# One denominator operation for two heads in both attentions of a two-layer backbone

### What is the reference?

```python
def attend(q, k, v, mask=None, sink=None):
    s = jnp.einsum('bqhgd,bkhd->bhgqk', q, k).astype(jnp.float32) * (HEAD_DIM ** -0.5)
    if mask is not None:
        s = jnp.where(mask, s, NEG)
    m = jnp.max(s, axis=-1, keepdims=True)
    if sink is not None:
        sk = sink.astype(jnp.float32)[None, :, :, None, None]
        m = jnp.maximum(m, sk)
    e = jnp.exp(s - m)
    den = jnp.sum(e, axis=-1, keepdims=True)
    if sink is not None:
        den = den + jnp.exp(sk - m)
    p = (e / den).astype(v.dtype)
    return jnp.einsum('bhgqk,bkhd->bqhgd', p, v)
```

### What was edited?

`denominators` is called once for two heads, at the D step of the odd head, waits until both heads' exponentials are there, and adds and inverts two columns at once. GpSimd's scaling stays one operation for each head, in its old place of the list, and now waits for the pair's reciprocal.

```diff
--- before.py
+++ after.py
@@ -1242,15 +1242,16 @@
             after_phase(dve, before)
             nden = 2 if l == 0 else 1
 
-            def denominator(h):
-                dve.wait_ge(s(f"exp_done{l}"), nden * h + nden)
+            def denominators(h):
+
+                dve.wait_ge(s(f"exp_done{l}"), nden * (h + 2))
                 d = den
                 if l == 0:
-                    nc.vector.tensor_tensor(rden[:, h:h + 1], den[:, h:h + 1], esink[:, h:h + 1],
+                    nc.vector.tensor_tensor(rden[:, h:h + 2], den[:, h:h + 2], esink[:, h:h + 2],
                                             ALU.add).then_inc(s(f"rden{l}"), 1)
-                    dve.wait_ge(s(f"rden{l}"), 2 * h + 1)
+                    dve.wait_ge(s(f"rden{l}"), h + 1)
                     d = rden
-                nc.vector.reciprocal(rden[:, h:h + 1], d[:, h:h + 1]).then_inc(s(f"rden{l}"), 1)
+                nc.vector.reciprocal(rden[:, h:h + 2], d[:, h:h + 2]).then_inc(s(f"rden{l}"), 1)
 
             for kind, g, i in steps:
                 j, n, keys, masks = groups[g]
@@ -1266,8 +1267,8 @@
                                                        op0=ALU.mult, op1=ALU.min).then_inc(s("smax0"), 1)
                     else:
                         nc.vector.tensor_reduce(negm[:, h:h + 1], sc, AX_X, ALU.max, negate=True).then_inc(s("smax1"), 1)
-                elif kind == "D":
-                    denominator(h)
+                elif kind == "D" and i % 2:
+                    denominators(h - 1)
                 elif kind == "T":
                     cg = first[g] + i
                     dve.wait_ge(s(f"pT_hi{l}"), cg + 1)
@@ -1307,7 +1308,7 @@
                 j, n, keys, masks = groups[g]
                 if kind == "D":
                     h = 4 * g + i
-                    pool.wait_ge(s(f"rden{l}"), per * (h + 1))
+                    pool.wait_ge(s(f"rden{l}"), per * (h // 2 + 1))
                     pr = prob[:, g % 2, i, 0:len(keys) * P]
                     nc.gpsimd.tensor_scalar(pr, pr, rden[:, h:h + 1], 1.0, ALU.mult,
                                             ALU.mult).then_inc(s(f"prob_norm{l}"), 1)
```

### What does the profiler show before the change?

The page is one execution under the profiler, slowest core; times in us unless marked ns, Lnnn a source line. Parts: engine busy times, 40 slices in busy tenths (PEclk is TensorE's granted clock), DMA queues, the critical chain, the costliest instruction groups (busy, mean ns, idle before and its releaser), DMA issues.

```text
span 1741.7 us, 22126 instructions
## 1 busy us (share of the span) xinstructions
PE 1544.9 (89%) x7492; PEld 1233.1 (71%) x7492; DVE 1071.2 (62%) x1518; ACT 726.3 (42%) x1233; POOL 601.4 (35%) x507
## 2 busy tenths in 40 slices
PE   7759877778999999998999868779988799999998
PEld 1637666546888888887888657657766588888786
DVE  2776788766866777653335465668984544444455
ACT  3312367323433233322343443258774444443453
POOL 1324134134222222221333434434440444443344
PEclk9979889899999999999999989889999899999999
DMA  8341000441434554420112211100002133332222
GB/s 326 117 150 49 1 1 1 161 130 57 131 98 126 169 169 132 118 63 30 61 63 66 62 49 49 49 0 1 1 1 97 37 97 96 96 96 79 76 94 103
DMA packets 129132, 143.85 MB, mean 83 GB/s; under 512 B 7158, under 2 KB 95482, under 8 KB 129060
## 3 DMA queue, kind: packets, MB, share of 16 engines
q1 hardware_dynamic: 129060, 142.90, 26.0%
HBM read 140.79 MB, written 2.10 MB: 82 GB/s over the span
## 4 chain that ended last, share of the span: by engine, by line
PE 71%; DVE 13%; ACT 5%; issue 4%; POOL 3%; DMA 2%; SPq 0%; POOLq 0%; ACTq 0%; DVEq 0%
PE ps L358 20%; PE ps L359 20%; PE ps L360 19%; PE ps L1188 3%; PE ps L1174 2%; DVE hT_lo L696 1%; ACT prob L1215 1%; DVE ada_acc_proj L498 1%; DVE pT_lo L1274 1%; DVE o_tmp L1283 1%; PE ps L515 1%; DVE hT_hi L694 1%; POOL prob L1312 1%; DMA start_w<-in_ada_w_dram 1%; ACT o_tmp L1236 1%
## 5 line engine op out<-in xcount | busy, mean ns | idle before, releaser
L350 POOL TENSOR_TENSOR w_lo<-raw,w_hi 128x1024 fp32r<-128x1024 f32 (+1 forms) x196 | 386.3, 1974 | 724.9 <-ACT w_hi L343 724.9
L358 PE MATMUL ps<-hT_hi,w_hi 128*128 128x512 f32 (+1 forms) x1072 | 383.8, 358 | 16.4 <-DVE hT_lo L696 16.2
L359 PE MATMUL ps<-hT_lo,w_hi 128*128 128x512 f32 (+1 forms) x1072 | 381.5, 356 | 0.0
L360 PE MATMUL ps<-hT_hi,w_lo 128*128 128x512 f32 (+1 forms) x1072 | 378.9, 353 | 0.0
L343 ACT ACTIVATE w_hi<-raw 128x1024 fp32r<-128x1024 f32 (+1 forms) x208 | 181.3, 873 | 209.6 <-PE ps L360 175.7
L358 PEld LDWEIGHTS ps<-hT_hi,w_hi 128*128 128x128 f32 x1072 | 202.9, 189 | 56.6 <-DVE hT_lo L696 20.3
L360 PEld LDWEIGHTS ps<-hT_hi,w_lo 128*128 128x128 f32 x1072 | 202.2, 189 | 30.0
L359 PEld LDWEIGHTS ps<-hT_lo,w_hi 128*128 128x128 f32 x1072 | 202.8, 189 | 27.8
L1798 DVE TENSOR_TENSOR g_lo<-act_g,g_hi 128x768 fp32r<-128x768 f32 (+1 forms) x84 | 106.6, 1277 | 165.8 <-ACT g_hi L1748 164.6
L358 PE MATMUL ps<-w_hi,hT_hi 128*128 128x512 f32 (+1 forms) x368 | 147.7, 401 | 34.7 <-POOL w_lo L350 16.2
L358 PE MATMUL ps<-w_hi,g_hi 128*128 128x512 f32 x420 | 166.8, 397 | 3.5 <-DVE g_lo L1798 3.0
(11 more groups left out here) (178 smaller groups left out, 2452.2 us busy)
## 6 DMA issues: line engine op xcount, KB each, us to landing
raw<-in_ffn_w_up_dram SPq DMA_DIRECT2D x84, 512.0 KB, 3.8
ada_w_up<-in_ada_w_dram SPq DMA_DIRECT2D x48, 512.0 KB, 4.1
raw<-in_ffn_w_down_dram SPq DMA_DIRECT2D x84, 256.0 KB, 2.6
start_w<-in_ada_w_dram SPq DMA_DIRECT2D x8, 1024.0 KB, 9.8
ada_w_proj<-in_ada_w_dram SPq DMA_DIRECT2D x16, 512.0 KB, 4.1
ada_w_out<-in_ada_w_dram SPq DMA_DIRECT2D x16, 512.0 KB, 4.6
raw<-in_c_w_qkv_dram SPq DMA_DIRECT2D x12, 512.0 KB, 3.6
raw<-in_ab_w_in_dram SPq DMA_DIRECT2D x8, 512.0 KB, 5.3
```

The source lines that it names most:

```text
L350: by.tensor_tensor(w_lo[:, slot, 0:width], raw[:, n % RAW, 0:width], w_hi[:, slot, 0:width].bitcast(F32), ALU.subtract).then_inc(lo_split, 1)
L358: nc.tensor.matmul(outp, s_hi, m_hi, start=first, stop=False, skip_group_check=True)
L359: nc.tensor.matmul(outp, s_hi, m_lo, start=False, stop=False, skip_group_check=True)
L360: return nc.tensor.matmul(outp, s_lo, m_hi, start=False, stop=last, skip_group_check=True)
```

### What were the times without the change?

| what | value |
|---|---|
| time, median of 3 (lowest, highest) | 1745.05 us (1742.83, 1745.16) |
| span of the profiled execution | 1741.7 us |
| attention, even layer | about 207 to 314 us of the span |
| attention, odd layer | about 1146 to 1304 us of the span |
| 1156 to 1230 us: PE, DVE, ACT, POOL busy | 67.8, 66.0, 58.9, 34.5 us of 74.0; granted clock 0.99 |
| 224 to 312 us: PE, DVE, ACT, POOL busy | 66.3, 72.6, 61.9, 35.4 us of 88.0; granted clock 0.90 |
| odd layer: TensorE idle ahead of L1188 for POOL's L1312 | 5.6 us, 15 times |

### What happened to the run time?

The kernel now needs 1.3% more time.

The changed kernel took 1766.26 us (median of 4, 1761.9 to 1769.94); the kernel before took 1744.26 us (median of 4, 1742.83 to 1745.16). The ratio is 1.0133, 95% interval 1.0114 to 1.0152 (the two medians by themselves give 1.0126): slower by 22 us.

A forecast was written before the change was run, and what follows sets the result against it. The prediction took both attentions to be bound by one chain through the engines, with GpSimd's scaling at the join of two groups. 14.6 + 7.9 - 1.5 = 21 us more gave 1766 us, between 1758 and 1780.

The forecast's parts named there:

- Main cause: At each group's join, GpSimd scales heads 2 and 3 in a row, so TensorE's transpose starts about 0.9 us later.
- the pair of heads 0 and 1 is also late, but not needed before the join: In each group, scaling of heads 0 and 1 comes later, but nothing needs it before the join; no loss counted.
- hardly any slack lies behind the later transposes: Copies, subtractions and maxima lead to the next group's last exponential; nearly all of 0.91 us comes back each group.
- The odd layer's term: Odd layer's attention: one exposed scaling of head 2 at each join, 16 x 0.91 = 14.6 us more.
- The even layer's term: Even layer's attention: four groups of each size, 4 x (0.48 + 0.69 + 0.80) = 7.9 us more.
- A lower clock: TensorE in the attentions: the longer pause could lower its granted clock, adding some 10 us; not in the sum.
- What fewer operations give back: VectorE: 56 reciprocals and 24 additions removed, 12.9 us of work, of which 1.5 us comes back.
- The way to a faster kernel: Inside the groups VectorE's queue sets the pace, later scaling is absorbed, 12.9 us come back: 1732 us; faster, chance 0.04.

### Why was the prediction right?

The prediction was 1766 us, a loss of 21 us; 1766.26 us and a loss of 22 us were measured. The mechanism and its main term held; that the sum came within 1 us is partly luck, because smaller terms missed in opposite directions.

- Main cause, as predicted and then shown: the pairing of heads 2 and 3 puts head 2's scaling by GpSimd (0.91 us for 768 keys) behind head 3's reciprocal, just ahead of the join, the point where TensorE's first transposes wait for all four scaled heads of a group. TensorE's wait there grew by 19.3 us in the two attentions, of a loss of 22.0 us. With only these two heads paired the kernel took 1765.2 us, against 1742.0 us before. With nothing paired and only GpSimd's scaling made to wait it took 1768.9 us. With all heads paired but head 2's scaling cut to two columns it took 1748.1 us.
- That the pair of heads 0 and 1 is also late, but not needed before the join: right. With only these two paired the kernel took 1743.9 us, ratio 1.0009 to the kernel before.
- That hardly any slack lies behind the later transposes: right. The steady round of the odd layer, from one group of four heads to the next, went from 9.76 to 10.65 us, 0.89 of the 0.91 us. Shortening head 2's scaling to 0.27 us brought the round down to 10.01 us, microsecond for microsecond.
- The odd layer's term was 14.6 us and 15.5 us were measured. The rounds give 16 x 0.89 = 14.2 us; most of the remaining 1.3 us go with the last round, which ran in part at a lower clock and took 11.9 us in place of 10.65. TensorE's wait for the scaling grew by 13.7 us there.
- The even layer's term was 7.9 us, a whole scaling for each of twelve groups, less its share of what VectorE gives back; the layer grew by 6.5 us in the profiled execution, and TensorE's wait for the scaling by 5.6 us (9.6 to 15.2). The term was sized too high, and it is the least certain one: with only heads 2 and 3 paired, and with nothing paired and the scaling late, the layer grew by 9.8 and 10.2 us, with the wait alike (15.3 and 15.8 us) but a lower mean clock, 0.82 and 0.83 for 0.85.
- A lower clock had been named as a way upward, worth some 10 us, and stood in the sum with nothing. In the profiled execution TensorE was busy 3.0 us longer in the two attentions for the same number of matmuls.
- What fewer operations give back was put at 1.5 us of 12.9 us of work. VectorE's busy time over the span fell by 7.8 us (1071.2 to 1063.4), and nothing of it was found in the time: with half of the operations spared and nothing delayed the time was that of before (interval 0.9999 to 1.0018), and the odd layer's round is 10.65 us with and without the merged operations. This term was sized too high too.
- So the sum came out closer than its terms. The waits took 19.3 us for the 22.5 us put on both layers; the 1.5 us that didn't come back and the 3.0 us of longer busy time made up for that.
- The way to a faster kernel, in which VectorE's queue sets the pace and all 12.9 us come back, did not come about. Between 1163 and 1300 us of the kernel before, VectorE's lines read (busy us, mean ns of one | idle before):
```profile
L1274 DVE TENSOR_TENSOR pT_lo<-ps,pT_hi 128x512 fp32r<-128x512 f32 x84 | 56.8, 689 | 7.8 <-ACT pT_hi L1226 7.4
...
L1253 DVE RECIPROCAL small<-small 128x1 f32<-128x1 f32 x57 | 9.0, 158 | 3.9 <-ACT prob L1215 2.6
```
VectorE is busy most of the time here (66.0 of 74.0 us between 1156 and 1230), but half of these 57 reciprocals can be spared and the round does not change: it is 10.65 us with and without them once the scaling is late. When the scaling isn't late, it is 9.76 us with and without a quarter of them. The Trainium skill, in Perfetto Trace Analysis, Optimizing Scalar/DVE Operations, says that grouping operations into larger ones can improve throughput if the engine is saturated. The trace shows what grouping saves, as two columns cost what one did (166 for 164 ns), and the runs bear out the condition: this chain isn't limited by VectorE's throughput, and the grouping brought nothing.

### What carries over to other kernels?

Before operations of several items are merged, ask of each item who consumes it and when: a merged operation is as late as its last input, and the early item's consumer loses the time in which it ran for free. Here up to 0.91 us of GpSimd work was hidden behind an exponential, and saving a reciprocal of 0.16 us exposed it at the join of every group, where the first transpose waits for all four heads. Where a merge is wanted for the engine that does it, merge only the pairs whose consumers stand away from a join: heads 0 and 1 could share an operation at no cost.

### What did the runs show of the hardware?

This loop runs close to TensorE's lower clock. At the odd layer's last join there is no next group to compute scores for. The kernel before, TensorE's timeline there:
```profile
1302.75 0.66 PE L1188 MATMUL ps<-ident,prob 128*128 128x128 f32 x4 [2.31 <-POOL prob L1312]
1303.16 0.47 PE L1198 MATMUL ps<-pT_hi,v 128*128 128x512 f32 x1
```
The kernel after:
```profile
1323.14 1.11 PE L1188 MATMUL ps<-ident,prob 128*128 128x128 f32 x4 [3.19 <-POOL prob L1313]
1323.91 0.78 PE L1198 MATMUL ps<-pT_hi,v 128*128 128x512 f32 x1
...
1324.91 1.05 PE L1188 MATMUL ps<-ident,prob 128*128 128x128 f32 x4
```
After 2.31 us of idling the four transposes took 0.66 us and the product with the values 0.47 us; after 3.19 us they took 1.11 and 0.78 us, and stayed so until 1328.3 us. The granted clock by stretch of the kernel after (us; busy us of PE, PEld, DVE, ACT, POOL; PEclk, DMA share, GB/s):
```profile
1308.00:1317.00 9.00, 7.25 (x43) 5.96 (x44) 7.16 (x12) 6.26 (x13) 3.07 (x4) 1.00 0.00 0
...
1324.00:1332.00 8.00, 7.46 (x35) 5.95 (x34) 4.20 (x7) 4.20 (x8) 1.12 (x2) 0.72 0.01 2
```
The Trainium skill, in TensorE: Matmul & The Clock Gate, What's actually happening, has two clock levels, 1.2 and 2.4 GHz, and nothing between. The rows agree as far as they go: from 1323.14 us on, three blocks of four transposes take 1.11, 1.05 and 1.05 us and the three behind them 0.66, 0.60 and 0.63 us, so the stretch's mean of 0.72 is made of two speeds.

In the even layer, kernels whose waits are alike run at the lower clock in different places. At the join near 271.4 us the four transposes took 1.11 us in the kernel after and 0.66 us in the one with only heads 2 and 3 paired; at the join near 262.2 us they took 0.66 and 1.12 us. The stretch of that layer in the kernel after, and in the one with only heads 2 and 3 paired, same columns as above:
```profile
207.00:322.00 115.00, 84.71 (x497) 71.30 (x496) 80.30 (x205) 74.20 (x206) 40.95 (x66) 0.86 0.00 1
```
```profile
205.00:324.00 119.00, 89.12 (x499) 75.91 (x499) 84.45 (x229) 74.70 (x207) 41.35 (x66) 0.82 0.00 1
```
The clock is 0.86 and 0.82, and the layer 115.7 and 119.0 us long. The four executions of the kernel after lie 8 us apart (1761.9 to 1769.94). A few microseconds of difference between kernels like these, in one profile each, are therefore no statement about the code; the steady rounds, which repeat within 0.03 us, are.
